# Sample stage of a hybrid attention model: order of loads, scores, values and delta rule

### Which function is being tuned?

```python
# gated delta rule, one step, 4 heads of 128 x 128
v_new = u_c - w_c @ S                      # S: the sample's state
o     = qg_c @ S + (q.k) * v_new
S     = S * gl_c + k (x) v_new             # an output
# sparse attention, 8 heads in 2 groups, over 4096 cached keys
o_cmp, imp = nsa_compressed(q, ...)        # scores on block means; softmax; importance
idx   = nsa_select_blocks(imp, ...)        # top 16 of 64 (first and last two forced)
o_sel = nsa_selected(q, ..., idx)          # softmax over the chosen blocks only, times values
o_win = window_attend(q, ...)              # softmax over the last 512 keys, times values
o = gates[0] * o_cmp + gates[1] * o_sel + gates[2] * o_win
```

### What does the change do?

- Loads: the block means and the scores are issued first, then tables and `VC`, the values of samples 0 and 1, then `pick`, `ng` and the eight states, then the values of the other samples. The first weights of the next phase are issued after the values of sample 5 instead of 4.
- VectorE takes the maximum of each block of 64 scores as soon as the scores are in, before the choice; after the choice it masks the 64 block maxima and takes the maximum of these.
- The mask, the exponential and the scaling of `SC` are done in two halves.
- The delta rule and the state update come after the choice and the turning of the weights, in pieces between the value products; the engines' other work is reordered to match.

```diff
 # SyncE's queue
+            sp.dma_start(KN, rows_of[:, :, 0:P]).then_inc(kn_in, 16)
+            sp.dma_start(SC[:, 0:PAST], r.sc_spilled).then_inc(sc_in, 16)
...
             for s in range(NS):
                 if s == 2:
+                    sp.dma_start(pick[:].rearrange("p s n -> p (s n)"), r.c_pick).then_inc(pick_in, 16)
+                    sp.dma_start(ng[:], r.delta_ng).then_inc(ng_in, 16)
+                    for n in range(NS):
+                        sp.dma_start(S[:, n], r.state_delta_S[0][n].rearrange("h d e -> d h e")).then_inc(s_in[n], 16)
                     sp.wait_ge(qkv_copied, 1)
                     sp.wait_ge(squared, 1)
...
-                if s == 4:
+                if s == 6:
                     for dst, src in first_load:
 # TensorE
+            values(0)
+            values(1)
             pe.wait_ge(prod_ready, 1)
             pe.matmul(r.ps[:, 2, 128:128 + 4 * NS], r.ones[:], prod[:], start=True, stop=True).then_inc(qk_summed, 1)
...
             mm.then_inc(ks_done, 1)
+            values(2)
             pe.wait_ge(ks_kept, 1)
             pe.transpose(r.ps[:, 2, 0:P], KS[:], r.ident[:]).then_inc(ks_turned, 1)
+            values(3)
             pe.wait_ge(delta_ready, 1)
...
             spreads(0)
             spreads(1)
+            values(4)
+            spreads(2)
+            spreads(3)
             pe.wait_ge(o_squared, 1)
             pe.matmul(r.ps[:, 2, 256:256 + 4 * NS], r.ones[:], os_[:], start=True, stop=True).then_inc(o_summed, 1)
+            values(5)
+            spreads(4)
+            spreads(5)
+            values(6)
+            spreads(6)
+            spreads(7)
+            values(7)
             gather(NS - 1).then_inc(mixed, 1)
 # ScalarE
+            act.wait_ge(sc_ntop, 1)
+            for u, (lo, hi) in enumerate(((0, PAST // 2), (PAST // 2, PAST + 1))):
+                act.wait_ge(sc_masked, u + 1)
+                act.activation(SC[:, lo:hi], SC[:, lo:hi], ACT.Exp, bias=ntop[:, 1:2], scale=0.125,
+                               accum_out=den[:, 1 + 2 * u:2 + 2 * u]).then_inc(sc_exped, 1)
 # VectorE
+            v.wait_ge(sc_in, 16)
+            v.tensor_reduce(blocks[:, 0:64], sv, AX.X, ALU.max).then_inc(blocks_top, 1)
 
             v.wait_ge(scored, 1)
...
             v.wait_ge(masked, 1)
-            v.tensor_tensor(sv, sv, mask[:].unsqueeze(2).to_broadcast([R, 64, 64]), ALU.add).then_inc(sc_masked, 1)
-            v.wait_ge(sc_masked, 1)
-            v.tensor_reduce(top[:, 1:2], SC, AX.X, ALU.max).then_inc(sc_top, 1)
+            v.wait_ge(blocks_top, 1)
+            v.tensor_tensor(blocks[:, 0:64], blocks[:, 0:64], mask[:], ALU.add).then_inc(blocks_masked, 1)
+            v.wait_ge(blocks_masked, 1)
+            v.tensor_reduce(top[:, 1:2], blocks[:], AX.X, ALU.max).then_inc(sc_top, 1)
             v.wait_ge(sc_top, 1)
-            v.tensor_scalar(ntop[:, 1:3], top[:, 1:3], -0.125, None, ALU.mult).then_inc(sc_ntop, 1)
+            v.tensor_scalar(ntop[:, 1:2], top[:, 1:2], -0.125, None, ALU.mult).then_inc(sc_ntop, 1)
+            for u in range(2):
+                half = slice(32 * u, 32 * u + 32)
+                v.tensor_tensor(sv[:, half, :], sv[:, half, :], mask[:, half].unsqueeze(2).to_broadcast([R, 32, 64]),
+                                ALU.add).then_inc(sc_masked, 1)
...
-            for s in range(NS):
-                moves(s)
...
-            v.tensor_scalar(SC, SC, coef[:, 1:2], None, ALU.mult)
+            for lo, hi in ((0, PAST // 2), (PAST // 2, PAST + 1)):
+                v.tensor_scalar(SC[:, lo:hi], SC[:, lo:hi], coef[:, 1:2], None, ALU.mult).then_inc(sc_scaled, 1)
...
+            sums_kept(3)
+            moves(0)
+            moves(1)
+            sums_kept(4)
+            moves(2)
+            moves(3)
+            sums_kept(5)
...
+            moves(4)
+            moves(5)
+            sums_kept(6)
+            moves(6)
+            moves(7)
...
+            sums_kept(7)
```

More of the change, by code:

```diff
@@ L2842, in sample_even_phase @@
         choice, top8, mask = sb("choice", [R, 72]), sb("top8", [R, 8]), sb("mask", [R, 64])
-        top, ntop, den, coef = sb("top", [R, 3]), sb("ntop", [R, 3]), sb("den", [R, 3]), sb("coef", [R, 3])
+        top, ntop, den, coef = sb("top", [R, 3]), sb("ntop", [R, 3]), sb("den", [R, 4]), sb("coef", [R, 3])
+        blocks = O4[0:R, 0, 0:65]
         pn, diag = sb("pn", [NS, 2, R]), sb("diag", [R, 2, R])
@@ L2852, in sample_even_phase @@
                  "pc_exped", "pc_coef", "pc_normed", "choice_set", "importance", "choice_ready", "choice_forced",
-                 "top8_ready", "replaced", "masked", "sc_masked", "sc_top", "sc_ntop", "sc_exped", "sw_exped",
+                 "top8_ready", "replaced", "masked", "sc_masked", "sc_top", "blocks_top", "blocks_masked", "sw_ntop", "den_added", "sc_ntop", "sc_exped", "sw_exped",
                  "den_inverted", "coef_ready", "sc_scaled", "diag_ready", "pn_summed", "pn_ready", "pt_turned",
@@ L2862, in sample_even_phase @@
          pc_exped, pc_coef, pc_normed, choice_set, importance, choice_ready, choice_forced,
-         top8_ready, replaced, masked, sc_masked, sc_top, sc_ntop, sc_exped, sw_exped,
+         top8_ready, replaced, masked, sc_masked, sc_top, blocks_top, blocks_masked, sw_ntop, den_added, sc_ntop, sc_exped, sw_exped,
          den_inverted, coef_ready, sc_scaled, diag_ready, pn_summed, pn_ready, pt_turned,
@@ L2879, in _ @@
             rows_of = r.sc_means.rearrange("s p b e -> (p b) s e")
-            sp.dma_start(rowsel[:].rearrange("p l n -> p (l n)"), r.c_rowsel).then_inc(rowsel_in, 16)
             sp.dma_start(KN, rows_of[:, :, 0:P]).then_inc(kn_in, 16)
-            for s in range(NS):
-                sp.dma_start(S[:, s], r.state_delta_S[0][s].rearrange("h d e -> d h e")).then_inc(s_in[s], 16)
+            sp.dma_start(SC[:, 0:PAST], r.sc_spilled).then_inc(sc_in, 16)
             for dst, src in ((group[:], r.c_group), (own[:], r.c_own), (headrow[:], r.c_headrow)):
                 sp.dma_start(dst, src).then_inc(tables_in, 16)
-            sp.dma_start(pick[:].rearrange("p s n -> p (s n)"), r.c_pick).then_inc(pick_in, 16)
-            sp.dma_start(ng[:], r.delta_ng).then_inc(ng_in, 16)
-            sp.dma_start(SC[:, 0:PAST], r.sc_spilled).then_inc(sc_in, 16)
+            sp.dma_start(rowsel[:].rearrange("p l n -> p (l n)"), r.c_rowsel).then_inc(rowsel_in, 16)
             sp.dma_start(VC, rows_of[:, :, P:2 * P]).then_inc(vc_in, 16)
@@ L2915, in _, with rows, spreads, gather @@
         def _(pe):
[L2916 to L2920, removed]
+            mix = r.ps[:, 1, 0:R]
+            def rows(lo, hi):
+                for j in range(lo, hi):
+                    mm = pe.matmul(cols(0, 64, 8)[:, j, :], rowsel[:, j, :], r.H[0:NSMALL, SMALL, T:N], start=True,
+                                   stop=True)
+                return mm
+            def spreads(s):
+                if s >= 2:
+                    pe.wait_ge(outer, s - 1)
+                pe.matmul(r.ps[:, 3 + s % 2, :], pick[:, s, :], vrow, start=True, stop=True).then_inc(spread, 1)
+            def gather(s):
+                pe.wait_ge(o4_kept, s + 1)
+                return pe.matmul(mix[:, s * 8:s * 8 + 8], O4[:, s % 2, :], sel[:], start=False,
+                                 stop=(s == NS - 1))
+            def values(s):
+                pe.wait_ge(vp_in[s % 4], 32 * (s // 4 + 1))
+                for g in range(NG + 1):
+                    for j in range(PGRP):
+                        n = 4 * g + j
+                        mm = pe.matmul(r.ps[32 * j:32 * j + 32, 5 + s % 2, 0:P], PTf[:, n * R + 8 * s:n * R + 8 * s + 32],
+                                       VP[s % 4][:, n, :], start=(g == 0), stop=(g == NG))
+                mm.then_inc(vp_used, 1)
+                if s:
+                    gather(s - 1)
             pe.wait_ge(q_spread, 1)
@@ L2931, in _ @@
             mm.then_inc(kc_turned, 1)
+            pe.wait_ge(tables_in, 48)
+            pe.matmul(r.ps[0:R, 5, 32:56], own[:], r.tok[0:NS, 8, R_NSA:R_NSA + 24], start=True, stop=True)
+            pe.wait_ge(kc_kept, 2)
+            for s in range(NS):
+                mm = pe.matmul(r.ps[0:R, 5, P:2 * P], Qs[:, s, :], KC[s // 4][:, s % 4, :], start=(s == 0), stop=(s == NS - 1))
+            mm.then_inc(scored, 1)
+            pe.wait_ge(rowsel_in, 16)
+            rows(0, 4)
+            pe.wait_ge(pc_normed, 1)
+            pe.matmul(r.ps[0:R, 6, 0:P], group[:], PC[:], start=True, stop=True).then_inc(importance, 1)
+            rows(4, 8)
+            pe.wait_ge(squared, 1)
+            pe.matmul(r.ps[:, 0, 0:8 * NS], r.ones[:], sq[:], start=True, stop=True).then_inc(sums_ready, 1)
+            pe.wait_ge(rn_ready, 1)
+            for b in range(5):
+                if b >= 2:
+                    pe.wait_ge(pt_kept, b - 1)
+                pe.wait_ge(sc_scaled, min(b // 2 + 1, 3))
+                for n in range(8 * b, min(8 * b + 8, 37)):
```

(157 more changed lines are left out.)

1 line of the change is left out of this document (removed).

### What did one profiled run look like?

How to read it: one execution, slowest core, us unless ns; L and a number is a source line. 1 busy time by engine, 2 the same in 40 slices (tenths; PEclk the granted TensorE clock), 3 DMA queues, 4 the chain that set the end, 5 groups by cost and what they waited for, 6 DMA issues and landing times. The chain is left out here.

```text
span 3392.4 us, 61157 instructions
## 1 busy us (share of the span) xinstructions
PE 3122.0 (92%) x24460; PEld 2906.4 (86%) x24460; DVE 1275.9 (38%) x2536; ACT 740.5 (22%) x1593; POOL 1000.4 (29%) x650
## 2 busy tenths in 40 slices
PE   7999588888888699999999999998889999999998
PEld 7999366666666599999998998997679999998998
DVE  6721666767675324000013226113865100004023
ACT  1100555555554203000000102001422100001011
POOL 3543111111110152233223243321462332232332
PEclk9999799999998699999999999998999999999999
DMA  4121333333335621111111112111340111111111
GB/s 140 43 50 33 107 109 103 107 105 107 103 105 151 254 83 44 50 56 62 62 34 52 46 39 91 47 44 32 119 135 15 50 50 49 37 49 47 43 51 72
DMA packets 328899, 252.31 MB, mean 74 GB/s; under 512 B 28624, under 2 KB 322393, under 8 KB 326932
## 3 DMA queue, kind: packets, MB, share of 16 engines
q1 hardware_dynamic: 327308, 238.57, 23.7%
q10 hardware_dynamic: 720, 8.55, 0.6%
q0 software_dynamic: 640, 2.10, 0.2%
HBM read 224.55 MB, written 45.66 MB: 80 GB/s over the span
## 5 line engine op out<-in xcount | busy, mean ns | idle before, releaser
L582 PE MATMUL ps<-X_rounded,c_w_hi 128*128 128x344 f32 x2712 | 872.8, 322 | 8.6 <-DVE c_xla L943 7.9
L584 PE MATMUL ps<-X_rounded,c_w_rounded 128*128 128x344 f32 x2712 | 868.5, 320 | 0.0
L583 PE MATMUL ps<-c_xla,c_w_hi 128*128 128x344 f32 x2112 | 674.0, 319 | 0.0
L527 POOL CAST c_w_hi<-c_w 128x1024 fp32r<-128x1024 f32 (+1 forms) x145 | 165.3, 1140 | 1261.1 <-DMA c_w<-in_w_ffn_gate 690.2
L582 PEld LDWEIGHTS ps<-X_rounded,c_w_hi 128*128 128x128 f32 x2712 | 509.7, 188 | 11.1 <-issue 9.0
L584 PEld LDWEIGHTS ps<-X_rounded,c_w_rounded 128*128 128x128 f32 x2712 | 509.5, 188 | 0.0
L583 PEld LDWEIGHTS ps<-c_xla,c_w_hi 128*128 128x128 f32 x2112 | 397.7, 188 | 0.6
L529 POOL TENSOR_TENSOR c_w_rounded<-c_w,c_w_hi 128x1024 fp32r<-128x1024 f32 (+1 forms) x145 | 387.5, 2672 | 11.6
L582 PE MATMUL ps<-c_f_hi,c_w_hi 128*128 128x344 f32 x1056 | 340.2, 322 | 15.7 <-DVE c_f_lo L1009 15.7
L1005 DVE TENSOR_TENSOR c_f<-c_silu,ps 128x344 f32 x108 | 55.4, 513 | 763.0 <-PE ps L584 763.0
L584 PE MATMUL ps<-c_f_hi,c_w_rounded 128*128 128x344 f32 x1056 | 338.3, 320 | 0.0
(11 more groups left out here) (540 smaller groups left out, 5256.8 us busy)
## 6 DMA issues: line engine op xcount, KB each, us to landing
X<-in_cache_nsa_kv SPq DMA_DIRECT2D x256, 192.0 KB, 2.4
c_w<-in_w_ffn_gate SPq DMA_DIRECT2D x44, 512.0 KB, 3.7
c_w<-in_w_ffn_up SPq DMA_DIRECT2D x44, 512.0 KB, 3.7
c_w<-in_w_ffn_down SPq DMA_DIRECT2D x32, 704.0 KB, 4.7
v_packed<-in_cache_nsa_kv SPq DMA_DIRECT2D x256, 64.0 KB, 2.5
in_even_w<-in_w_in_even SPq DMA_DIRECT2D x52, 256.0 KB, 3.1
c_w<-in_w_in_odd SPq DMA_DIRECT2D x50, 256.0 KB, 3.2
x_spilled<-H ACTq DMA_DIRECT2D x2, 4128.0 KB, 12.1
```

The lines of the kernel that those rows point to most:

```text
L527: pool.tensor_copy(whi, wraw).then_inc(w_split, 1)
L582: pe.matmul(dst, whi, xhi, start=first, stop=False)
L583: pe.matmul(dst, whi, xlo, start=False, stop=False)
L584: return pe.matmul(dst, wlo, xhi, start=False, stop=last)
```

### How fast was the old version?

| | us |
|---|---|
| median of 3 runs | 3408.03 (3405.18 to 3415.06) |
| the profiled execution, its own time | 3394.21 |
| its span in the profile | 3392.4 |
| PE busy (TensorE matmul) | 3122.0 (92%) |
| DVE busy (VectorE) | 1275.9 (38%) |
| ACT busy (ScalarE) | 740.5 (22%) |
| POOL busy (GpSimd) | 1000.4 (29%) |
| mean granted TensorE clock | 0.961 of full |

### What was predicted before the run?

Vector and scalar work on the score tile, then the value loads, set the pace in turn. Closing 22 us of near-idle DMA, with 2 us taken back, gives -20 us: 3388 us, 8 times in 10 between 3378 and 3399.

### What happened to the run time?

Change in run time: -0.54%.

The changed kernel takes 3390.89 us (median of 13 runs, 3382.66 to 3401.97) against 3411.49 us (13 runs, 3398.57 to 3421.04) for the kernel before beside it. The ratio is 0.9946, with a 95% interval of 0.9933 to 0.996: 18.4 us less, between 13.6 and 22.9 us (the two medians themselves are 20.6 us apart).

A forecast was written before the change was run, and what follows sets the result against it.

The forecast's parts named there:

- The earlier start: Ahead of the first value product: values start near 1113, 25 us earlier, with the state update moved behind.
- The gap that can be closed: In the value loads, which wait for free buffers: about 22 us of near-idle DMA that can be closed.
- what is given back behind the loads: Late in the phase: a late store and the vector work between values take back some 2 us.
- The way to end slower that was named: TensorE waits between value products for delta rule and spreads at 1.2 GHz, freeing buffers late: about 3414 us; slower chance 0.03.

### Why was the prediction right, and which term was mis-sized?

The forecast was 3388 us, 20 us less, because value products that start earlier would fill a gap of near-idle transfers. The kernel took 3390.89 us, 18.4 us less (13.6 to 22.9). All places below are from the start of the phase, in one profiled execution of each kernel.

**Main cause.** Each sample's value products free the buffer into which a later sample is loaded. Before, the four buffers were full from 50 us after the start of the phase, and the transfers moved 2 GB/s for 18 us, until the products of the first sample, begun at 63.5 us, were done. In the changed kernel the first products start at 38.0 us, the transfers move 368 GB/s in that same stretch, and the last value load lands at 75.0 instead of 97.2 us. With the delta rule and the state updates put back ahead of the value products, everything else as changed, the first products started at 58.6 us, the transfers ran dry again (share 0.29 over 14 us), the last load landed at 92.1 us, and the kernel took 3410.63 us, ratio 1.0001 (0.9987 to 1.0015) to before: the gain was gone. The later issue of the next phase's weights was still in that kernel, so by itself it gave nothing that the times show.

**The earlier start (forecast 25 us, measured 25.5 us).** Its pieces came nearly as forecast. Scores and block maxima were to be ready 6 us earlier relative to before; the mask started at 19.4 us instead of 25.6 us. The 4.4 us maximum, about 2 us of the mask (only its first half is waited for) and the 10.8 us that VectorE and ScalarE spent on state updates ahead of the exponential left the path: the exponential started at 21.8 instead of 45.3 us. The last 2.0 us come between it and the first value product.

**The gap that can be closed (forecast 22 us, measured 22.2 us).** This is how much earlier the last value load landed. In the five kernels that do all the work it landed 33.5 to 37.0 us after the first value product had started, whatever had set that start: 63.5 and 97.2 (before), 58.6 and 92.1 (updates ahead of the values), 48.5 and 84.3 (loads in the old order), 44.2 and 80.3 (maximum after the choice), 38.0 and 75.0 us (changed).

The size came out, but its reason only in part: the prediction called all 22 us near-idle transfers, and the near-idle stretch was 18 us long. The other 4 us are bytes that left the stretch between it and the last landing. There the queues moved some 10.0 MB before and 8.6 MB after, at 343 and 345 GB/s (rates times lengths of the windows, so estimates): about 0.5 MB had been moved in the first 50 us, and about 0.9 MB came behind the last landing, where the queue of the state stores moved 0.86 MB. The agreement to 0.2 us is partly luck.

**The step that was mis-sized: what is given back behind the loads (forecast 2 us, measured 7.8 us in the trace).** From the last landing to the next phase's first product it takes 15.2 us instead of 7.4. The prediction's 2 us were for a late store and vector work. The trace splits the growth in three, of which only the last was in the sum:

- 3.6 us: the last sample's load is in, but TensorE is still in sample 6 and in the last two spreads, a pair that took 3.78 us there (clock 0.50 of full) and 1.98 us earlier in the phase (clock 1.00). So 1.8 of the 3.6 us are the clock's.
- 1.9 us: the last sample's 72 products run at the lower clock (0.51 of full, against 1.00 before), 4.07 us instead of 2.17 us. This isn't shown to come from the change: these products took 3.56 to 4.07 us in the traces of all five other kernels, also with every state update left out or ahead of the values, and 2.17 us only in the one trace of before.
- 2.3 us: the last state store and, in GpSimd's order behind it, the weight split of the next phase (3.4 us) end after the last gather. With the state updates left out this stretch fell from 6.7 back to the 4.4 us of before.

So 22.2 less 7.8 leaves 14.4 us in the trace, against 20 forecast. The times give 18.4 us, and 14.4 lies inside their interval; in each of the four variants, too, the trace's difference to before lies inside the interval of its times. That the times came so near the forecast, with this term 5.8 us too small, is therefore partly luck or partly the chance of two single traces (the 1.9 us of the clock for one): which, isn't settled.

**The way to end slower that was named,** TensorE standing between value products for the spreads at the low clock, was real but small: without any state update the phase ended 4.2 us earlier in the trace. The step that made it large in the prediction, spreads that delay the freeing of buffers, could not happen: the spreads stand behind sample 3's products, and eight samples in four buffers need only the products of samples 0 to 3 to free room. The loads of samples 4 to 6 had landed about 7 us ahead of their products, so delays there ate slack, and only the last sample's delay reached the end.

**What the parts are worth** does not add up by their effect on the start. In the trace the next phase came 11.2 us later with the updates ahead of the values, 5.3 us later with the old load order and 1.8 us later with the maximum after the choice (first value product 20.6, 10.5 and 6.2 us later). For the latter two the last load landed 9.3 and 5.3 us later, but then the last sample's products started at once, where the changed kernel had kept that load waiting for 3.6 us.

### What carries over to other kernels?

Where a consumer frees the buffers of a saturated load stream, look for the stretch in which the transfers run dry: its length, here 18 us, is the main part of what an earlier start of the consumer can give, and bytes moved to other stretches add to it (the last landing came 22.2 us earlier). Work that is not needed by the consumer (here the state update) belongs behind its start, not ahead. Then forecast the stretch after the last landing as a term of its own, because work put between the consumer's pieces reappears there once the loads no longer hide it: here 5.9 to 7.8 of 22.2 us, the upper figure with the lower clock counted in. And compare phases, each from its own start, when the totals of the profiled executions wander by more than the change.

### What did the runs show of the hardware?

TensorE stopped in the middle of one sample's 72 products, with no semaphore wait in the program there. "<-issue" marks an idle time for which the profile shows no wait. Timeline of the changed kernel, TensorE alone:

```profile
1129.13 2.13 PE L2940 MATMUL ps<-H 128*32 128x128 f32 x67
1133.92 0.42 PE L2940 MATMUL ps<-H 128*32 128x128 f32 x5 [2.66 <-issue]
```

The stop came behind the same 67th product in the three other kernels with the same instructions up to there: 1.57 us (maximum after the choice), 1.14 us (old load order), 1.85 us (no state updates). The kernel before and the one with the updates ahead of the values show no such stop in their value products. The transfer queues of the changed kernel from 1131 to 1132 us, inside the stop (queue, kind: packets, MB, share):

```profile
q8 instruction: 1, 0.02, 5.5%
```

One packet of the instruction queue ran there, while the value loads kept all engines full (402 GB/s from 1120 to 1138). That fits TensorE waiting for its next block of instructions behind the loads. It was not tested: no run varied it. The Trainium skill, "Runtime: NRT & Kernel Launch", section "Instruction fetch mechanics", says that an engine's sequencer fetches its instructions in 16 KiB blocks through a DMA queue of its own and that this is mostly hidden; the size agrees with the one packet of 0.02 MB, and the stop of 2.66 us is what was not hidden, if the reading is right.

The granted clock fell on the last products although TensorE's row shows it busy (the ends of its products are modelled, so this isn't TensorE at its peak): from 1151.04 to 1158.04 it was busy 7.00 of 7.00 us and the clock 0.74 of full, and the last sample's products then took 4.07 us at 0.51, against 2.17 us before at 1.00. TensorE's busy time in that stretch includes spreads and gathers with only 8 rows or 8 columns. The Trainium skill, "TensorE: Matmul & The Clock Gate", section "Part 1: The HAM clock gate", says that the throttled state is the default and that activity releases it; this trace shows the lower level, 1.2 GHz, coming back while the engine's row shows it as busy, so a busy row alone did not keep the clock released here.
